# Up pairs of a hybrid layer's MLP: w_hi meets [x_hi|x_lo] as one 512-column operand, GpSimd adds the halves of the results

## The chip, the cores and the metric

The kernel is one program for one core of a Trainium2 chip. Its metric is the device time of one execution in microseconds. Before the change the median of three runs is 804.97 us (804.44 to 805.31). The engines are called as the profile calls them: PE is TensorE (PEld its weight loads), ACT is ScalarE, DVE is VectorE, POOL is GpSimd, SP is the sync engine, which issues DMAs.

## The reference

One layer of a streaming encoder on 512 tokens of width 1024: a hybrid mixer, and then an MLP with a squared ReLU. Only the first half of the MLP, the up projection, is touched.

```python
def sq_relu_mlp(h, w_up, w_down):
    return jnp.square(jax.nn.relu(h @ w_up)) @ w_down
    ...
    h = rms_norm(x, g_pre_mlp[l]) * (1.0 + sc_f) + sh_f
    y = sq_relu_mlp(h, w_mlp_up[l], w_mlp_down[l])
    x = x + gt_f * rms_norm(y, g_post_mlp[l])
```

`w_up` is 1024 x 4096 and `w_down` 4096 x 1024, all in float32.

## The kernel before

**Precision by splitting.** Each float32 operand is split into a high and a low part in the type fp32r, and a product is three matmuls (helper `mm3`, L444 to L448): high by high, high weight by low activation, low weight by high activation. ACT makes the high parts by copying, DVE the low parts by subtracting.

**The up projection.** The 32 column blocks of `w_up` are worked off in two ways. The first four (`NCONV`) are plain (`up_first`). The other 28 form 14 pairs (`NPAIR`), and each pair is a 2 x 2 block product in the manner of Strassen and Winograd, with seven products instead of eight. The rows of `w_up` are halved, the two column blocks of the pair are the second dimension, and the 512 tokens are halved into 256 (`TOK`). The seven weight operands of a pair (`wop_hi`, `wop_lo`) are four quarters or sums of quarters, which DVE forms in `sums`; the activation operands are quarters of `h2` or the four combinations `tx`. One product (`product`) is four blocks of 128 rows, each by `mm3`: 12 matmuls of 256 columns. A pair is 84 matmuls, and PE takes the products in the order A11, A12, S2, S1, S3, S4, A22.

**The results.** The products accumulate in three PSUM banks (`R1`, `R2`, `R3`), of which the 256 columns of `0:TOK` are used, and two sets of three banks alternate. Several products share `R1`, so its content is copied out between them: ACT copies `p1_sb` after A11, `u2_sb` after S2, and from `R2` `p5_sb` after S1. DVE adds the copies to what stands in PSUM: C11 and C12 into `cf[:, 0]`, C22 into `c22_sb`. C21 stays in `R1`. ACT then takes ReLU and Square (`hidden_f1`, `hidden_f2`), with scale -1 for the second block, and writes `hid`.

**The order of the work** is written by hand, once for each engine, in a function `pair(n, b, more)` that `over_pairs` calls for the 14 pairs (ten of them in a hardware loop). Each engine works its own list off in order; semaphores tie them. PE's third product waits for `p1_copied`, its fifth for `u2_copied`, its sixth for `p5_copied`, its seventh for `c22_ready`. ACT does ReLU and Square of the pair before at the beginning of a pair, ahead of `p1_sb`. SP loads `up_raw` for pair n (four DMAs of 256 KB) once the low parts of pair n - 2 are done.

**POOL's list.** The down projection uses the same scheme, and its weight sums are formed in DRAM. POOL issues them as 32 pieces (`sum_piece`), from the middle of the kernel on: a DMA that writes the start value, a wait for it, a DMA that adds the second value, and ahead of the next piece a wait for that.

```python
            def sum_piece(n):
                dst, start, more = pieces[n]
                wait(pool, sums_in, sums_count(n))
                pool.dma_start(dst, start).then_inc(sums_in, 16)
                pool.wait_ge(sums_in, sums_count(n) + 16)
                pool.dma_start(dst, more, accum_op=ALU.add).then_inc(sums_in, 16)
```

Of the kernel before, what the change touches and what calls it, by code (L numbers as in the profile page):

```python
# [5 lines left out]
def hybrid_layer_kernel(nc, x, c, w_mod, b_mod, g_pre_mix, g_post_mix, w_in, conv_a_w, conv_a_b,  # L6
# [69 lines left out]
    with ctx:  # L76
# [48 lines left out]
        h2_hi = at("h2_hi", [P, 2, NB, TOK], O_YB, f32r)  # L125
        h2_lo = at("h2_lo", [P, 2, NB, TOK], O_YB + 16 * KIB, f32r)
# [47 lines left out]
        tx_hi = [at(f"tx_hi{i}", [P, NB // 2, TOK], off, f32r)  # L174
                 for i, off in enumerate((O_HM, O_HM + 4 * KIB, O_MB, O_MB + 8 * KIB))]
        tx_lo = [at(f"tx_lo{i}", [P, NB // 2, TOK], off, f32r)
                 for i, off in enumerate((O_HM + 8 * KIB, O_HM + 12 * KIB, O_MB + 4 * KIB, O_MR))]
# [516 lines left out]
        def _(pool):  # L694
# [46 lines left out]
            for n in range(len(pieces)):  # L741
                sum_piece(n)


        @block.scalar
        def _(act):
# [288 lines left out]

            def hidden_f1(n):
                act.wait_ge(c12_ready, n + 1)
                A(cf[:, 0, :], cf[:, 0, :], ACT.Relu).then_inc(cf1_relu, 1)
                act.wait_ge(cf1_relu, n + 1)
                A(hid[:, ds(NCONV + 2 * n, 1), :], cf[:, 0:1, :], ACT.Square).then_inc(hid_ready, 1)  # L1040
# [16 lines left out]
            def down_hi(i):  # L1057
# [131 lines left out]
        def _(dve):  # L1189
# [348 lines left out]
            def pair(n, b, more):  # L1538
# [18 lines left out]
                wait(dve, cf2_relu, 2 * n)  # L1557
                V.tensor_tensor(c22_sb[:, :], p5_sb[:, :], ps[:, R1[b], 0:TOK], ALU.add).then_inc(c22_ready, 1)
# [7 lines left out]
                V.tensor_tensor(cf[:, 0, TOK:SEQ], u2_sb[:, :], ps[:, R2[b], 0:TOK], ALU.add).then_inc(c12_ready, 1)  # L1566
# [101 lines left out]
        def _(pe):  # L1668
# [244 lines left out]
            def pair(n, b, more):
# [3 lines left out]
                wait(pe, cf2_relu, 2 * n - 3)  # L1917
                product(OP_A11, *h11, R1[b], True, True)
# [3 lines left out]
                product(OP_A12, *h21, R3[b], True, True)  # L1922
# [18 lines left out]
                product(OP_A22, tx_hi[TX4], tx_lo[TX4], R1[b], False, True)  # L1941
# [67 lines left out]
```

## Time and profile before

| | |
|---|---|
| median of three runs | 804.97 us (804.44 to 805.31) |
| the profiled execution | 805.0 us, span 803.4 us |
| granted clock of TensorE, mean | 0.994 |
| PE busy | 793.8 us (99%) |
| DVE busy | 566.2 us (70%) |
| ACT busy | 475.8 us (59%) |
| POOL busy | 81.5 us (10%) |

In the table by windows a row has the stretch, its length, the busy time and number of instructions of PE, PEld, DVE, ACT and POOL, the granted clock (1.00 is full speed), the DMA share and GB/s. Matmuls overlap in the records, so the sum of their durations is more than PE's busy time; what one costs is the distance from its start to the start of the next. Waits of the instructions that only issue DMAs are shown as idle time ahead of them. Line numbers are those of the kernel before, unless said otherwise.

### The profile page before, as it was taken

To read this page: it belongs to the slowest core of one execution; us is meant where nothing else is said; L and a number is where in the kernel's file an instruction comes from. 1 tells how busy PE (TensorE), PEld (TensorE's weight loads), DVE (VectorE), ACT (ScalarE), POOL (GpSimd) and SP (SyncE) were. 2 spreads that over 40 slices of the span, in tenths; PEclk is the share of its full clock that TensorE was granted. 3 is DMA by queue.
4 is the path that set the end of the run, shared out by engine and by line. 5 is a ranking of instruction groups with operands and counts; after the bars stand their busy time and mean duration, and the time that the engine had idled before them with its cause. 6 is when DMAs were issued, how large, how long until landed. Compare 5 with 4: busy or idle time off the path is not lost.

```text
span 803.4 us, 12177 instructions
## 1 busy us (share of the span) xinstructions
PE 793.8 (99%) x4196; PEld 686.3 (85%) x4196; DVE 566.2 (70%) x714; ACT 475.8 (59%) x682; POOL 81.5 (10%) x94
## 2 busy tenths in 40 slices
PE   8999999999999999999999999999999999999996
PEld 8888788888888888888888889999999988888885
DVE  4776666666676556555587479877777598887778
ACT  6457777766664434444233566666666665555654
POOL 1540000001111011111111111101110000000000
PEclk8999999999999999999999999999999999999999
DMA  9961433327589999999977866778775495665502
GB/s 321 347 178 36 111 112 111 111 85 207 141 222 320 265 244 290 261 277 265 274 195 234 211 136 153 164 203 195 176 196 139 142 364 186 199 197 181 199 1 104
DMA packets 150949, 155.73 MB, mean 194 GB/s; under 512 B 5868, under 2 KB 118660, under 8 KB 150660
## 3 DMA queue, kind: packets, MB, share of 16 engines
q1 hardware_dynamic: 139300, 121.71, 49.2%
q0 software_dynamic: 11552, 33.57, 19.6%
q8 instruction: 20, 0.33, 0.2%
q14 instruction: 13, 0.11, 0.0%
q10 hardware_dynamic: 64, 0.02, 0.0%
HBM read 153.18 MB, written 35.65 MB: 235 GB/s over the span
## 4 chain that ended last, share of the span: by engine, by line
PE 97%; DVE 1%; DMA 0%; issue 0%; ACT 0%; ACTq 0%; DVEq 0%
PE ps L446 31%; PE ps L448 31%; PE ps L447 31%; PE ps L1684 1%; DVE xs L1631 1%; PE ps L1705 0%; DMA erows<-in_b_mod_dram 0%; DVE y L1621 0%; PE ps L1849 0%; PE ps L1692 0%; PE ps L1718 0%; DVE w_lo L1570 0%; PE ps L1822 0%; PE ps L1821 0%; PE ps L1731 0%
## 5 line engine op out<-in xcount | busy, mean ns | idle before, releaser
L446 PE MATMUL ps<-ht_hi,w_hi 128*128 128x512 f32 x448 | 175.5, 392 | 0.0
L447 PE MATMUL ps<-ht_lo,w_hi 128*128 128x512 f32 x448 | 174.7, 390 | 0.0
L448 PE MATMUL ps<-ht_hi,w_lo 128*128 128x512 f32 x448 | 174.5, 390 | 0.0
L1197 DVE TENSOR_TENSOR w_lo<-raw,w_hi 128x1024 fp32r<-128x1024 f32 x68 | 82.9, 1223 | 53.0 <-ACT w_hi L756 52.2
L446 PEld LDWEIGHTS ps<-ht_hi,w_hi 128*128 128x128 f32 x448 | 84.4, 188 | 18.6 <-issue 1.0
L448 PEld LDWEIGHTS ps<-ht_hi,w_lo 128*128 128x128 f32 x448 | 84.2, 188 | 17.8
L447 PEld LDWEIGHTS ps<-ht_lo,w_hi 128*128 128x128 f32 x448 | 84.2, 188 | 17.4
L756 ACT ACTIVATE w_hi<-raw 128x1024 fp32r<-128x1024 f32 x68 | 71.1, 1051 | 36.3 <-PE ps L448 24.5
L446 PE MATMUL ps<-w_hi,hd_hi 128*128 128x512 f32 x224 | 87.3, 390 | 0.0
L448 PE MATMUL ps<-w_hi,hd_lo 128*128 128x512 f32 x224 | 87.2, 389 | 0.0
L447 PE MATMUL ps<-w_lo,hd_hi 128*128 128x512 f32 x224 | 87.2, 389 | 0.0
L446 PE MATMUL ps<-tx_hi,wop_hi 128*128 128x256 f32 x224 | 63.4, 283 | 0.0
L447 PE MATMUL ps<-tx_lo,wop_hi 128*128 128x256 f32 x224 | 63.4, 283 | 0.0
L448 PE MATMUL ps<-tx_hi,wop_lo 128*128 128x256 f32 x224 | 63.4, 283 | 0.0
L1055 ACT ACTIVATE hd_hi<-hid 128x1024 fp32r<-128x1024 f32 x28 | 29.7, 1060 | 54.1 <-PE ps L448 54.1
L1575 DVE TENSOR_TENSOR hd_lo<-hid,hd_hi 128x1024 fp32r<-128x1024 f32 x28 | 34.3, 1225 | 27.0 <-ACT hd_hi L1055 27.0
L446 PEld LDWEIGHTS ps<-w_hi,hd_hi 128*128 128x128 f32 x224 | 42.0, 188 | 9.0 <-DVE w_lo L1570 0.2
L447 PEld LDWEIGHTS ps<-w_lo,hd_hi 128*128 128x128 f32 x224 | 42.0, 188 | 8.7
L448 PEld LDWEIGHTS ps<-w_hi,hd_lo 128*128 128x128 f32 x224 | 42.0, 188 | 8.7
L734 POOL DMA_DIRECT2D w_dn_sums<-in_w_mlp_down_dram x32 | 33.3, 1040 | 155.9 <-DMA w_dn_sums<-w_dn_sums 78.1
L1387 DVE SCALAR_TENSOR_TENSOR modb<-modraw,c_act,modb 128x512 f32 (+1 forms) x64 | 47.9, 748 | 1.4 <-DMA modraw<-in_w_mod_dram 0.2
L446 PE MATMUL ps<-h_hi,wop_hi 128*128 128x256 f32 x168 | 47.5, 283 | 0.0
(255 smaller groups left out, 1716.3 us busy)
## 6 DMA issues: line engine op xcount, KB each, us to landing
raw<-in_w_in_dram SPq DMA_DIRECT2D x48, 512.0 KB, 5.4
w_dn_sums<-in_w_mlp_down_dram POOLq DMA_DIRECT2D x48, 512.0 KB, 6.4
modraw<-in_w_mod_dram SPq DMA_DIRECT2D x32, 512.0 KB, 5.7
up_raw<-in_w_mlp_up_dram SPq DMA_DIRECT2D x56, 256.0 KB, 5.0
raw_y<-w_dn_sums SPq DMA_DIRECT2D x24, 512.0 KB, 4.2
mod_raw<-in_w_mod_dram SPq DMA_DIRECT2D x32, 256.0 KB, 7.3
w_dn_sums<-w_dn_sums POOLq DMA_DIRECT2D x16, 512.0 KB, 4.9
raw<-in_w_mlp_down_dram SPq DMA_DIRECT2D x12, 512.0 KB, 4.8
```

The source lines that it names most:

```text
L446: nc.tensor.matmul(dst, l_hi, r_hi, start=first, stop=False, skip_group_check=chained)
L447: nc.tensor.matmul(dst, l_hi, r_lo, start=False, stop=False, skip_group_check=chained)
L448: return nc.tensor.matmul(dst, l_lo, r_hi, start=False, stop=last, skip_group_check=chained)
L734: pool.dma_start(dst, more, accum_op=ALU.add).then_inc(sums_in, 16)
L756: A(w_hi[:, slot, :], raw[:, slot, :], ACT.Copy).then_inc(w_hi_ready, 1)
L1055: A(hd_hi[:, a % 2, :, :], hid_part(upper, late, g), ACT.Copy).then_inc(hd_hi_ready, 1)
L1197: V.tensor_tensor(w_lo[:, slot, :], raw[:, slot, :], f(w_hi[:, slot, :]), ALU.subtract).then_inc(w_lo_ready, 1)
L1387: V.scalar_tensor_tensor(modb[:, ds(n * HALF, HALF)], modraw[:, j % 2, a, :], c_act[:, 2 * j + a:2 * j + a + 1], modb[:, ds(n * HALF, HALF ...
L1575: V.tensor_tensor(hd_lo[:, a % 2, :, :], hid_part(*HD_PART[p], g), f(hd_hi[:, a % 2, :, :]), ALU.subtract).then_inc(hd_lo_ready, 1)
L1631: V.scalar_tensor_tensor(xs[:, t, cs], y2[:, t % 2, cs], stat[:, t:t + 1], xs[:, t, cs], ALU.mult, ALU.add).then_inc(z_out, 1)
L1684: nc.tensor.transpose(dst, ident[:, :], ident[:, :])
```

## The change

The high and the low part of an activation operand are now addressed as one operand. The tiles `h2`, `tx01`, `tx2`, `tx3` lie where `h2_hi`, `h2_lo`, `tx_hi`, `tx_lo` lay, and a view of each takes 256 columns of the high part and 256 of the low part. A block is two matmuls: `wop_hi` by these 512 columns into both halves of a bank, and `wop_lo` by the 256 columns of the high part into the first half. A pair is 56 matmuls instead of 84.

The result of each product is therefore in two halves that have to be added. ACT's copies and DVE's sums work on 512 columns, DVE writes its sums back over `p1_sb`, `p5_sb` and `u2_sb`, and ACT also copies C21 out of `R1` (`c21_copy`). GpSimd adds the halves of the four results into `cf` (`whole`), and counts them in `cf1_sum` and `cf2_sum`. ReLU takes both token halves in one instruction for each block. Of POOL's 32 pieces 21 stay ahead of the pairs; the other 11 are put into pairs 0 to 10, between the adds. PE's waits for `cf2_relu` become waits for `c21_copied`.

The diff, cut to its core; C22 and C12 of DVE are changed as C11 is, and the calls of `product` only pass the joined operands:

```diff
-        h2_hi = at("h2_hi", [P, 2, NB, TOK], O_YB, f32r)
-        h2_lo = at("h2_lo", [P, 2, NB, TOK], O_YB + 16 * KIB, f32r)
+        h2 = at("h2", [P, 2, 2, NB, TOK], O_YB, f32r)
+        h2_hi, h2_lo = h2[:, 0], h2[:, 1]
...
-        p1_sb = at("p1_sb", [P, TOK], O_MR + 4 * KIB)
-        u2_sb = at("u2_sb", [P, TOK], O_MR + 5 * KIB)
-        p5_sb = at("p5_sb", [P, TOK], O_MR + 6 * KIB)
-        c22_sb = at("c22_sb", [P, TOK], O_MR + 7 * KIB)
+        p1_sb = at("p1_sb", [P, 2 * TOK], O_RING + 14 * KIB)
+        u2_sb = at("u2_sb", [P, 2 * TOK], O_MR + 4 * KIB)
+        p5_sb = at("p5_sb", [P, 2 * TOK], O_MR + 6 * KIB)
+        c21_sb = at("c21_sb", [P, 2 * TOK], O_RING + 30 * KIB)
...
-            for n in range(len(pieces)):
+            EARLY_SUMS = 21
+            for n in range(EARLY_SUMS):
                 sum_piece(n)
+
+            def whole(dst, parts, semaphore):
+                nc.gpsimd.tensor_tensor(dst, parts[:, 0:TOK], parts[:, TOK:2 * TOK], ALU.add).then_inc(semaphore, 1)
+
+            for n in range(NPAIR):
+                b, piece = n % 2, EARLY_SUMS + n
+                if piece < len(pieces):
+                    dst, start, more = pieces[piece]
+                    pool.wait_ge(sums_in, sums_count(piece))
+                    pool.dma_start(dst, start).then_inc(sums_in, 16)
+                wait(pool, hid_ready, NCONV + 2 * n - 1 if n else 0)
+                pool.wait_ge(c11_ready, n + 1)
+                whole(cf[:, 0, 0:TOK], p1_sb, cf1_sum)
+                if piece < len(pieces):
+                    pool.wait_ge(sums_in, sums_count(piece) + 16)
+                    pool.dma_start(dst, more, accum_op=ALU.add).then_inc(sums_in, 16)
+                wait(pool, hid_ready, NCONV + 2 * n if n else 0)
+                pool.wait_ge(c22_ready, n + 1)
+                whole(cf[:, 1, TOK:SEQ], p5_sb, cf2_sum)
+                pool.wait_ge(c12_ready, n + 1)
+                whole(cf[:, 0, TOK:SEQ], u2_sb, cf1_sum)
+                pool.wait_ge(c21_copied, n + 1)
+                whole(cf[:, 1, 0:TOK], c21_sb, cf2_sum)
...
+            def c21_copy(n, b):
+                wait(act, cf2_sum, 2 * n)
+                A(c21_sb[:, :], ps[:, R1[b], :], ACT.Copy).then_inc(c21_copied, 1)
+
             def hidden_f1(n):
-                act.wait_ge(c12_ready, n + 1)
+                act.wait_ge(cf1_sum, 2 * n + 2)
                 A(cf[:, 0, :], cf[:, 0, :], ACT.Relu).then_inc(cf1_relu, 1)
...
-            def hidden_f2_relu(n, b):
-
-                act.wait_ge(prod_done, PRODUCTS * n + AFTER_P4)
-                wait(act, hid_ready, NCONV + 2 * n)
-                A(cf[:, 1, 0:TOK], ps[:, R1[b], 0:TOK], ACT.Relu, scale=-1.0).then_inc(cf2_relu, 1)
-                act.wait_ge(c22_ready, n + 1)
-                A(cf[:, 1, TOK:SEQ], c22_sb[:, :], ACT.Relu, scale=-1.0).then_inc(cf2_relu, 1)
+            def hidden_f2_relu(n):
+
+                act.wait_ge(cf2_sum, 2 * n + 2)
+                A(cf[:, 1, :], cf[:, 1, :], ACT.Relu, scale=-1.0).then_inc(cf1_relu, 1)
...
                 wait(act, prod_done, PRODUCTS * n)
+                if not first:
+                    c21_copy(n - 1, 1 - b)
...
-                wait(act, c11_ready, n)
+                wait(act, cf1_sum, 2 * n - 1)
                 if first:
                     act.wait_ge(tx_f32, 4)
-                A(p1_sb[:, :], ps[:, R1[b], 0:TOK], ACT.Copy).then_inc(p1_copied, 1)
+                A(p1_sb[:, :], ps[:, R1[b], :], ACT.Copy).then_inc(p1_copied, 1)
...
-                wait(act, c12_ready, n)
-                A(u2_sb[:, :], ps[:, R1[b], 0:TOK], ACT.Copy).then_inc(u2_copied, 1)
+                wait(act, cf1_sum, 2 * n)
+                A(u2_sb[:, :], ps[:, R1[b], :], ACT.Copy).then_inc(u2_copied, 1)
...
-                wait(act, c22_ready, n)
-                A(p5_sb[:, :], ps[:, R2[b], 0:TOK], ACT.Copy).then_inc(p5_copied, 1)
+                wait(act, cf2_sum, 2 * n - 1)
+                A(p5_sb[:, :], ps[:, R2[b], :], ACT.Copy).then_inc(p5_copied, 1)
...
-                V.tensor_tensor(cf[:, 0, 0:TOK], p1_sb[:, :], ps[:, R3[b], 0:TOK], ALU.add).then_inc(c11_ready, 1)
+                V.tensor_tensor(p1_sb[:, :], p1_sb[:, :], ps[:, R3[b], :], ALU.add).then_inc(c11_ready, 1)
...
-            def product(op, x_hi, x_lo, bank, opens, closes):
+            def product(op, x, bank, opens, closes):
                 for k in range(NB // 2):
                     cs = slice(k * P, (k + 1) * P)
-                    last = mm3(ps[:, bank, 0:TOK], wop_hi[:, op, cs], wop_lo[:, op, cs], x_hi[:, k, :], x_lo[:, k, :],
-                               opens and k == 0, closes and k == NB // 2 - 1, True)
+                    nc.tensor.matmul(ps[:, bank, :].rearrange("p (a n) -> p a n", a=2), wop_hi[:, op, cs], x[:, :, k, :],
+                                     start=opens and k == 0, stop=False, skip_group_check=True)
+                    last = nc.tensor.matmul(ps[:, bank, 0:TOK], wop_lo[:, op, cs], x[:, 0, k, :],
+                                            start=False, stop=closes and k == NB // 2 - 1, skip_group_check=True)
                 last.then_inc(prod_done, 1)
```

On POOL, in the middle of the up pairs, stood before only the DMAs of the pieces, each with a wait for the one ahead of it:

```order
L734 DMA w_dn_sums<-in_w_mlp_down_dram 256x1x512 [waits sums_in]
L732 DMA w_dn_sums<-w_dn_sums 16x8192 [waits sums_in]
L734 DMA w_dn_sums<-in_w_mlp_down_dram 256x1x512 [waits sums_in]
L732 DMA w_dn_sums<-w_dn_sums 16x8192 [waits sums_in]
L734 DMA w_dn_sums<-in_w_mlp_down_dram 256x1x512 [waits sums_in]
L732 DMA w_dn_sums<-w_dn_sums 16x8192 [waits sums_in]
```

In the changed kernel these are POOL's rows of two pairs; `p1_sb`, `p5_sb`, `u2_sb` and `c21_sb` are the halved results of C11, C22, C12 and C21:

```order
L757 DMA w_dn_sums<-in_w_mlp_down_dram 256x1x512 [waits sums_in]
L750 TENSOR_TENSOR cf_134<-p1_sb_130 128x256 [waits c11_ready,hid_ready]
L763 DMA w_dn_sums<-in_w_mlp_down_dram 256x1x512 [waits sums_in]
L750 TENSOR_TENSOR cf_134<-p5_sb_132 128x256 [waits c22_ready,hid_ready]
L750 TENSOR_TENSOR cf_134<-u2_sb_131 128x256 [waits c12_ready]
L750 TENSOR_TENSOR cf_134<-c21_sb_133 128x256 [waits c21_copied]
L757 DMA w_dn_sums<-w_dn_sums 16x8192 [waits sums_in]
L750 TENSOR_TENSOR cf_134<-p1_sb_130 128x256 [waits c11_ready,hid_ready]
L763 DMA w_dn_sums<-in_w_mlp_down_dram 256x1x512 [waits sums_in]
L750 TENSOR_TENSOR cf_134<-p5_sb_132 128x256 [waits c22_ready,hid_ready]
L750 TENSOR_TENSOR cf_134<-u2_sb_131 128x256 [waits c12_ready]
L750 TENSOR_TENSOR cf_134<-c21_sb_133 128x256 [waits c21_copied]
```

Four adds with waits of their own now stand among the two DMAs of each piece.

On ACT, before, a pair in the straight part behind the loop (pair 12) begins with the high part for A22, then ReLU and Square of the pair before, the copy of `p1_sb` and the high parts of the next pair:

```order
L1034 ACTIVATE wop_hi_131<-up_raw_133 128x512 [waits prod_done]
L1038 ACTIVATE cf_140<-cf_140 128x512 [waits c12_ready]
L1040 ACTIVATE hid_59<-cf_140 128x512 [waits cf1_relu]
L1093 ACTIVATE p1_sb_136<-ps 128x256 [waits c11_ready,prod_done]
L1023 ACTIVATE wop_hi_131<-up_raw_133 128x1024 [waits up_raw_in1,prod_done]
```

In the changed kernel the same stretch is:

```order
L1066 ACTIVATE c21_sb_133<-ps 128x512 [waits cf2_sum,prod_done]
L1062 ACTIVATE wop_hi_125<-up_raw_127 128x512
L1070 ACTIVATE cf_134<-cf_134 128x512 [waits cf1_sum]
L1072 ACTIVATE hid_59<-cf_134 128x512 [waits cf1_relu]
L1127 ACTIVATE p1_sb_130<-ps 128x512 [waits cf1_sum,prod_done]
L1051 ACTIVATE wop_hi_125<-up_raw_127 128x1024 [waits up_raw_in1,prod_done]
```

The copy of C21 is new at its head, the copies are twice as wide, and ReLU waits for POOL's `cf1_sum` instead of DVE's `c12_ready`.

## Rows read from the trace of the kernel before

**Rows 1.** what bounds the kernel: engine busy and the chain, from the page

```profile
PE 793.8 (99%) x4196; PEld 686.3 (85%) x4196; DVE 566.2 (70%) x714; ACT 475.8 (59%) x682; POOL 81.5 (10%) x94
...
PE 97%; DVE 1%; DMA 0%; issue 0%; ACT 0%; ACTq 0%; DVEq 0%
```

**Rows 2.** windows: length, busy of PE, PEld, DVE, ACT, POOL, then clock, DMA

```profile
526.00:536.00 10.00, 10.00 (x86) 10.00 (x85) 8.05 (x11) 6.93 (x13) 1.04 (x1) 1.00 0.70 159
```

**Rows 3.** timeline of PE (start us, duration us, instruction), up pairs and their end

```profile
553.81 0.28 PE L446 MATMUL ps<-h_hi,wop_hi 128*128 128x256 f32 x1
...
563.89 0.28 PE L446 MATMUL ps<-h_hi,wop_hi 128*128 128x256 f32 x1
...
644.65 0.47 PE L446 MATMUL ps<-w_hi,hd_hi 128*128 128x512 f32 x1
```

**Rows 4.** timeline of PE, 512-column matmuls of the mixer stage, 14 apart

```profile
299.78 0.39 PE L447 MATMUL ps<-ht_lo,w_hi 128*128 128x512 f32 x1
...
302.95 0.39 PE L446 MATMUL ps<-ht_hi,w_hi 128*128 128x512 f32 x1
```

**Rows 5.** timeline of ACT at the start of a pair

```profile
554.01 0.63 ACT L1034 ACTIVATE wop_hi<-up_raw 128x512 fp32r<-128x512 f32 x1 [0.30 <-PE ps L448]
554.55 0.62 ACT L1038 ACTIVATE cf<-cf 128x512 f32<-128x512 f32 x1
555.32 0.63 ACT L1040 ACTIVATE hid<-cf 128x512 f32 x1 [0.15 <-ACT cf L1038]
555.86 0.36 ACT L1093 ACTIVATE p_sb<-ps 128x256 f32<-128x256 f32 x1
```

**Rows 6.** timeline of DVE: a 128x256 sum with PSUM, and a 128x512 difference

```profile
508.35 0.41 DVE L1551 TENSOR_TENSOR cf<-p_sb,ps 128x256 f32<-128x256 f32 x1
...
554.88 0.69 DVE L1535 TENSOR_TENSOR wop_lo<-up_raw,wop_hi 128x512 fp32r<-128x512 f32 x1
```

**Rows 7.** timeline of POOL: DMAs that it issues, and its idle time before them

```profile
498.57 0.68 POOL L732 DMA_DIRECT2D w_dn_sums<-in_w_mlp_down_dram  x1 [5.63 <-DMA w_dn_sums<-in_w_mlp_down_dram]
...
509.21 0.51 POOL L732 DMA_DIRECT2D w_dn_sums<-w_dn_sums  x1 [5.25 <-DMA w_dn_sums<-in_w_mlp_down_dram]
...
521.35 0.51 POOL L732 DMA_DIRECT2D w_dn_sums<-w_dn_sums  x1 [6.09 <-DMA w_dn_sums<-in_w_mlp_down_dram]
...
536.50 0.52 POOL L732 DMA_DIRECT2D w_dn_sums<-w_dn_sums  x1 [8.20 <-DMA w_dn_sums<-in_w_mlp_down_dram]
...
560.37 0.52 POOL L732 DMA_DIRECT2D w_dn_sums<-w_dn_sums  x1 [5.75 <-DMA w_dn_sums<-in_w_mlp_down_dram]
565.09 1.05 POOL L734 DMA_DIRECT2D w_dn_sums<-in_w_mlp_down_dram  x1 [4.20 <-DMA w_dn_sums<-w_dn_sums]
572.88 0.51 POOL L732 DMA_DIRECT2D w_dn_sums<-w_dn_sums  x1 [6.74 <-DMA w_dn_sums<-in_w_mlp_down_dram]
577.25 1.04 POOL L734 DMA_DIRECT2D w_dn_sums<-in_w_mlp_down_dram  x1 [3.86 <-DMA w_dn_sums<-w_dn_sums]
586.15 0.51 POOL L732 DMA_DIRECT2D w_dn_sums<-w_dn_sums  x1 [7.85 <-DMA w_dn_sums<-in_w_mlp_down_dram]
590.92 1.04 POOL L734 DMA_DIRECT2D w_dn_sums<-in_w_mlp_down_dram  x1 [4.26 <-DMA w_dn_sums<-w_dn_sums]
597.39 0.51 POOL L732 DMA_DIRECT2D w_dn_sums<-w_dn_sums  x1 [5.43 <-DMA w_dn_sums<-in_w_mlp_down_dram]
```

**Rows 8.** timeline of SP: the first of a pair's loads

```profile
555.84 0.37 SPq L655 DMA_DIRECT2D up_raw<-in_w_mlp_up_dram  x1
```

**Rows 9.** groups of POOL by line: xcount, busy us, mean ns, idle

```profile
L704 POOL TENSOR_TENSOR w_lo<-raw,w_hi 128x768 fp32r<-128x768 f32 x8 | 14.7, 1845 | 16.5 <-ACT w_hi L780 16.5
...
L709 POOL TENSOR_TENSOR ht_lo<-xnt,ht_hi 128x512 fp32r<-128x512 f32 x7 | 9.1, 1297 | 11.5 <-ACT ht_hi L788 11.3
```

**Rows 10.** table by windows, first microseconds of the kernel

```profile
4.00:6.00 2.00, 0.94 (x5) 0.49 (x4) 0.00 (x0) 1.99 (x3) 0.00 (x0) 1.00 1.03 394
...
16.00:18.00 2.00, 2.00 (x11) 2.00 (x12) 0.49 (x4) 0.56 (x2) 1.41 (x1) 0.50 1.06 301
```

More of the change, by code:

```diff
@@ L173, in hybrid_layer_kernel @@
         tx = at("tx", [P, 4, NB // 2 * TOK], O_HT + 16 * KIB)
[L174 to L177, printed above, removed]
+        tx01 = at("tx01", [P, 2, 2, NB // 2, TOK], O_HM, f32r)
+        tx2 = at("tx2", [P, 2, NB // 2, TOK], O_MB, f32r)
+        tx3 = at("tx3", [P, 3, NB // 2, TOK], O_MB + 8 * KIB, f32r)
+        tx_both = [tx01[:, :, 0], tx01[:, :, 1], tx2[:, :], tx3[:, 0::2]]
+        tx_hi = [part[:, 0] for part in tx_both]
+        tx_lo = [part[:, 1] for part in tx_both]
         wop_hi = at("wop_hi", [P, PRODUCTS, QUAD], O_RING, f32r)
@@ L1034, in op_hi_a22 @@
                 A(wop_hi[:, OP_A22, :], up_raw[:, b, 1, :], ACT.Copy).then_inc(wop_hi_ready, 1)
+            def c21_copy(n, b):
+                wait(act, cf2_sum, 2 * n)
+                A(c21_sb[:, :], ps[:, R1[b], :], ACT.Copy).then_inc(c21_copied, 1)
             def hidden_f1(n):
[L1037 removed]
+                act.wait_ge(cf1_sum, 2 * n + 2)
                 A(cf[:, 0, :], cf[:, 0, :], ACT.Relu).then_inc(cf1_relu, 1)
[L1039 removed]
+                act.wait_ge(cf1_relu, 2 * NPAIR if isinstance(n, int) and n == NPAIR - 1 else 2 * n + 1)
                 A(hid[:, ds(NCONV + 2 * n, 1), :], cf[:, 0:1, :], ACT.Square).then_inc(hid_ready, 1)
@@ L1556, in pair @@
                 dve.wait_ge(p5_copied, n + 1)
-                wait(dve, cf2_relu, 2 * n)
-                V.tensor_tensor(c22_sb[:, :], p5_sb[:, :], ps[:, R1[b], 0:TOK], ALU.add).then_inc(c22_ready, 1)
+                V.tensor_tensor(p5_sb[:, :], p5_sb[:, :], ps[:, R1[b], :], ALU.add).then_inc(c22_ready, 1)
                 if more:
@@ L1565, in pair @@
                 dve.wait_ge(u2_copied, n + 1)
-                V.tensor_tensor(cf[:, 0, TOK:SEQ], u2_sb[:, :], ps[:, R2[b], 0:TOK], ALU.add).then_inc(c12_ready, 1)
+                V.tensor_tensor(u2_sb[:, :], u2_sb[:, :], ps[:, R2[b], :], ALU.add).then_inc(c12_ready, 1)
             def split_lo_down(i):
@@ L1916, in pair @@
                 pe.wait_ge(wop_lo_ready, SPLITS * n + 1)
-                wait(pe, cf2_relu, 2 * n - 3)
-                product(OP_A11, *h11, R1[b], True, True)
+                wait(pe, c21_copied, n - 1)
+                product(OP_A11, h11, R1[b], True, True)
                 if isinstance(n, int) and n == 1:
@@ L1921, in pair @@
                 wait(pe, c11_ready, n - 1)
-                product(OP_A12, *h21, R3[b], True, True)
+                product(OP_A12, h21, R3[b], True, True)
                 pe.wait_ge(wop_lo_ready, SPLITS * n + 2)
@@ L1926, in pair @@
                     pe.wait_ge(tx_lo_ready, 2)
-                product(OP_S2, tx_hi[TX2], tx_lo[TX2], R1[b], False, True)
+                product(OP_S2, tx_both[TX2], R1[b], False, True)
                 wait(pe, c12_ready, n - 1)
-                product(OP_S1, tx_hi[TX1], tx_lo[TX1], R2[b], True, True)
+                product(OP_S1, tx_both[TX1], R2[b], True, True)
                 pe.wait_ge(wop_lo_ready, SPLITS * n + 3)
@@ L1933, in pair @@
                     pe.wait_ge(tx_lo_ready, 3)
-                product(OP_S3, tx_hi[TX3], tx_lo[TX3], R1[b], False, True)
+                product(OP_S3, tx_both[TX3], R1[b], False, True)
                 pe.wait_ge(p5_copied, n + 1)
-                product(OP_S4, *h22, R2[b], False, True)
+                product(OP_S4, h22, R2[b], False, True)
                 pe.wait_ge(wop_lo_ready, SPLITS * n + 4)
@@ L1940, in pair @@
                     pe.wait_ge(tx_lo_ready, 4)
-                product(OP_A22, tx_hi[TX4], tx_lo[TX4], R1[b], False, True)
+                product(OP_A22, tx_both[TX4], R1[b], False, True)
             over_pairs(pe, pair)
```

27 lines of the change are left out of this document (16 added, 11 removed).

## The prediction

> **What bounds the kernel now.** I read the page first. TensorE (PE) is busy for 99% of the span and holds 97% of the chain that ended last [rows 1], so only what shortens or interrupts PE's own stream can move the end. Then I took the table by windows for a stretch of the up pairs: in 10 us ACT is busy for 6.93, DVE for 8.05 and POOL for 1.04, at a granted clock of 1.00 [rows 2]. The three helpers have room in it, if their work can be shared out freely. Whether it can is a matter of order, so I went on to the timelines of PE [rows 3, 4], ACT [rows 5], DVE [rows 6] and above all POOL [rows 7], and looked in each for the distance from one start to the next, not for the busy time.
>
> In PE's timeline two products over `h2` begin each pair. From the start of one pair (553.81) to the same place in the next (563.89) are 10.08 us for 84 matmuls, so 0.120 us each, with no gap [rows 3]. The stage ends at 644.65, where the first matmul of the down stage stands [rows 3]. With 14 pairs of 10.08 us it began at 503.5.
>
> **PE's part of the change: less by 5.3 us.** A 512-column matmul of this operand type stands 0.2264 us from the next (302.95 - 299.78 = 3.17 us for 14) [rows 4], against 0.120 for 256 columns [rows 3]. Twice 256 columns in one instruction thus cost 13.6 ns less than in two. A block was 3 x 0.120 = 0.360 us and becomes 0.2264 + 0.120 = 0.3464. There are 14 pairs x 7 products x 4 blocks = 392, so 392 x 0.0136 = 5.3 us, and a pair is 9.70 us, a product 1.386. That the 512 columns come from two pieces of memory is not in the trace: it may cost nothing or, at most, all of the 13.6 ns. As the next parts show, PE waits in most pairs anyway, so this bound moves the end by less than 2 us.
>
> The Trainium skill ("TensorE: Matmul & The Clock Gate", section "Wait — 56ns, not 53.3ns?") puts the fixed part of a matmul at full clock at about 2.5 ns beyond its columns. By that figure, an estimate from the page, merging would bring 392 x 2.5 ns = 1 us; the rows of this case do not agree, as they have 13.6 ns, and the measurement decides.
>
> **ACT's part: PE waits 0.4 us in every pair.** The third product needs ACT's copy `p1_sb`. Before, ACT begins a pair 0.20 us after PE does (554.01), with `wop_hi`, ReLU, Square and the copy, which ends at 555.86 + 0.36 = 556.22; PE needs it at 553.81 + 2.88 = 556.69 [rows 3, 5]. The spare time is 0.47 us. Now a copy `c21_sb` of 128x512 goes ahead of them (0.54 us, the spacing of 554.01 and 554.55), and `p1_sb` is itself 128x512 (0.62 by the nearest rows, against 0.36) [rows 5]. The chain is 0.20 + 0.54 + 0.54 + 0.77 + 0.54 + 0.62 = 3.21 us, and PE now comes at 2 x 1.386 = 2.77: it waits 0.44, and with a copy from PSUM possibly a little quicker I take 0.4. Over 14 pairs that is 5.6 us, which alone takes the 5.3 back: a pair that nothing else holds is 10.1 us. This lengthening also covers the wider copies and sums. DVE's three sums go from 128x256 (0.41) to 128x512 (0.69 by a row of that size) [rows 6]: 0.84 us a pair, into the 1.95 us that DVE has free in 10 [rows 2]. Uncovered they would cost 14 x 0.84 = 11.8 us.
>
> **POOL's part: the wait that takes over.** POOL had only one thing to do here: piece after piece of the weight sums in DRAM. Each piece is two DMAs, a start (L732) and an accumulating one (L734), and POOL's queue stands still until each has landed. Issue to next issue, a whole piece takes (597.39 - 509.21) / 7 = 12.60 us on average in this stage. The shortest is 509.21 - 498.57 = 10.64, the longest 536.50 - 521.35 = 15.15 [rows 7]. Nobody waited for it.
>
> Now 21 pieces stay ahead and 11 are put between the sums of pairs 0 to 10. In POOL's row the order is: start DMA n, add of C11, accumulating DMA n (waits until the start has landed), adds of C22, C12 and C21, start DMA n+1 (waits until the accumulation has landed). Behind each waiting DMA stand adds for which ACT waits: ReLU and Square of pair n need the C12 add, and they stand in ACT's queue ahead of `p1_sb` of pair n+1, for which PE waits. So one pair can't take less than one piece, and a piece takes more than the 10.1 us of a pair in every cycle that I have.
>
> Which cycle? The loads `up_raw` (four of 256 KB, of which the first is at 555.84 [rows 8]) follow the low part of `wop`, 2 us into a pair. In the new order PE's pair starts just ahead of the accumulating DMA, so those loads run beside it each time. The accumulation with a load begun right behind it is the one at 565.09, which took 572.88 - 565.09 = 7.79 us; the start DMAs near it took 565.09 - 560.37 = 4.72, 577.25 - 572.88 = 4.37 and 590.92 - 586.15 = 4.77, on average 4.6 [rows 7]. I take 7.8 + 4.6 = 12.4 us. The bounds are 10.64 and 15.15.
>
> **The sum.** The first C11 sum of DVE starts at 508.35 [rows 6] and takes 0.69, POOL's add 0.75. That add is not in the trace at this size: 128x768 takes 1845 ns and 128x512 takes 1297 [rows 9], so 2.14 ns a column and 0.75 us at 256; bounds are 0.4 and 1.3, and each add counts only a few times, since it lies within the wait for DMAs. So the first accumulating DMA is issued at 509.8 (its start landed long before), and the eleventh at 509.8 + 10 x 12.4 = 633.8. From there: issue 1.04 [rows 7], two adds 1.5, ReLU and Square 0.77 + 0.54, copy 0.62, so PE's third product of pair 11 at 638.3; its last five products 6.9; pairs 12 and 13 at 10.1 each, as POOL has no DMA left: the stage ends at 665.4 instead of 644.65. That is +20.8 us. Behind it nothing changes: the last Square has the first two groups of the down stage (48 matmuls x 0.2264 = 10.9 us) as its cover, against some 6 us for the copy, adds and activations. The profiled execution took 805.0 us (span 803.4), the median of the runs 804.97, so the forecast is **826 us**. PE's own 5.3 us are in it, but only the last pairs and the first two can keep them.
>
> The Trainium skill ("GPSIMD Engine Reference", section "Specifications") says that GpSimd shares its SBUF interfaces with VectorE and suffers when VectorE reads two SBUF inputs, as it does for most of this stage. If the adds took 1.3 us instead of 0.75 by that, two of them would lie in the closing stretch, for +1.1 us once, and 0.55 us more in pairs that wait for no DMA. No row of POOL in this stage shows a compute instruction, so the trace neither agrees nor disagrees.
>
> **The rivals.**
>
> *Quick pieces.* Slower pairs bring fewer `up_raw` loads per microsecond, so pieces may run like the fastest, 10.64 us. Then the eleventh accumulation is 17.6 us earlier, and the time 808.4. Against it: the loads now meet the accumulation every time.
>
> *POOL never holds PE* (the change does nothing but parts one and two): -5.3 + 5.6, so 805.3. It would need a piece to take under 10.1 us; of the cycles shown none does.
>
> *Faster.* If `c21_sb` and the wide copy cost ACT so little that `p1_sb` is there at 2.77 us, and POOL's pieces hide, all of the 5.3 us is kept: 799.7. The point from which it decides is a chain of 2.77 us instead of 3.21, and a piece of under 9.70 us instead of 10.64 at best. Rows against both.
>
> *Slow pieces or a falling clock.* At 15.15 us for each piece the time is 826 + 27.5 = 853.5. PE is idle for 12.4 - 9.7 = 2.7 us in each held pair. Early in the kernel PE was busy for only 0.94 of 2 us at clock 1.00, and later at 0.50 although busy [rows 10]. At 0.50 a product costs 1.386 us more; the idle time absorbs two such products a pair. If four ran so, nine pairs would cost 9 x 2.8 = 25 us more, 851.
>
> **How the numbers follow.** Pieces of 11 to 13.3 us, which is 812 to 835: 82%. Quick pieces, 805.5 to 811: 7%. POOL not holding PE: 3%. Faster: 3%. Over 835: 5%. The range 811 to 835 follows from cycles of 10.9 to 13.3 (each 0.1 us is 1 us). What a measurement of this kernel can tell from no change is about 0.2%, or 1.6 us. Faster 0.03, within it 0.04, slower 0.93.
>
> **What would show it.** In the trace after: 512-column matmuls 0.226 and 256-column ones 0.120 us apart; PE idle some 2.7 us ahead of the third product from pair 2 or 3 to pair 11, released by ACT's `p1_sb`; ACT idle ahead of its ReLU, released by POOL; POOL idle only for DMAs, starts 12.4 us apart; the last three pairs about 10.1 us. The forecast fails if pieces land in under 10.1 us, or if the clock falls in the pairs.

## The result and the profile after

The changed kernel takes 828.94 us (median of 4 runs, 828.01 to 830.01), the kernel before, measured beside it, 805.14 (804.44 to 805.57). The ratio is 1.0297 with a 95% interval of 1.0279 to 1.0315: slower by 23.8 us. The profiled execution took 829.08 us with a span of 827.4, against 805.0 and 803.4 before, so its difference is 24.0 us. The forecast was 826, in a range of 811 to 835.

The page of the changed kernel, its busy times and its chain that ended last, which answer to [rows 1]:

```profile
PE 800.0 (97%) x3804; PEld 668.9 (81%) x3804; DVE 605.3 (73%) x714; ACT 490.8 (59%) x682; POOL 137.6 (17%) x150
...
PE 78%; issue 7%; DVE 6%; ACT 4%; POOL 3%; DMA 1%; ACTq 0%; DVEq 0%; SPq 0%; POOLq 0%
```

PE's share of the chain fell from 97% to 78%. "Issue", DVE, ACT and POOL have come in: PE now waits for a loop of other engines. The list of waits over the up pairs names the loop (waiting engine, tile and line, what it waited for, us in total, times, longest):

```profile
POOL w_dn_sums L763 <- DMA w_dn_sums<-w_dn_sums: 28.6, 8, 3.9
POOL w_dn_sums L757 <- DMA w_dn_sums<-in_w_mlp_down_dram: 27.9, 9, 4.2
...
PE ps L1938 <- ACT p_sb L1127: 15.6, 12, 2.9
...
ACT cf L1070 <- POOL cf L750: 11.8, 9, 2.6
```

Read from the bottom to the top it is the path of the forecast: ACT's ReLU waits for POOL's adds, PE for ACT's `p1_sb`, and POOL waits for the DMAs of its pieces. One turn of it in POOL's timeline, against [rows 7] (start us, us, instruction, idle time before it and what ended it):

```profile
568.34 0.54 POOL L757 DMA_DIRECT2D w_dn_sums<-w_dn_sums  x1 [3.24 <-DMA w_dn_sums<-in_w_mlp_down_dram]
569.41 1.05 POOL L750 TENSOR_TENSOR cf<-p_sb 128x256 f32<-128x256 f32 x1 [0.53 <-DVE p_sb L1585]
574.41 1.05 POOL L763 DMA_DIRECT2D w_dn_sums<-in_w_mlp_down_dram  x1 [3.95 <-DMA w_dn_sums<-w_dn_sums]
575.05 1.19 POOL L750 TENSOR_TENSOR cf<-p_sb 128x256 f32<-128x256 f32 x1
575.75 1.17 POOL L750 TENSOR_TENSOR cf<-u_sb 128x256 f32<-128x256 f32 x1
576.44 1.16 POOL L750 TENSOR_TENSOR cf<-c_sb 128x256 f32<-128x256 f32 x1
581.18 0.54 POOL L757 DMA_DIRECT2D w_dn_sums<-w_dn_sums  x1 [3.59 <-DMA w_dn_sums<-in_w_mlp_down_dram]
```

The start DMA is issued at 568.34, the C11 add runs, and then the queue is still for 3.95 us until the start has landed (574.41). The adds of C22, C12 and C21 come out in one burst behind it, 0.7 us apart. All three inputs were there when their turn came; the last of them, C21's copy on ACT, started at 574.04. On ACT and PE the same turn goes on:

```profile
574.54 0.62 ACT L1062 ACTIVATE wop_hi<-up_raw 128x512 fp32r<-128x512 f32 x1
576.95 0.63 ACT L1070 ACTIVATE cf<-cf 128x512 f32<-128x512 f32 x1 [1.79 <-POOL cf L750]
577.72 0.63 ACT L1072 ACTIVATE hid<-cf 128x512 f32 x1
578.25 0.58 ACT L1127 ACTIVATE p_sb<-ps 128x512 f32<-128x512 f32 x1
```

```profile
578.88 0.79 PE L1938 MATMUL ps<-tx,wop_hi 128*128 128x512 f32 x1 [2.19 <-ACT p_sb L1127]
```

ReLU starts at 576.95, just as the C12 add ends (575.75 + 1.17 = 576.92), Square and the copy follow, and PE starts its third product at 578.88, after 2.19 us of nothing.

Two groups of DVE in the pairs show what I had not put into the sum (xcount | busy us, mean ns):

```profile
L1566 DVE TENSOR_TENSOR wop_lo<-sums,wop_hi 128x1024 fp32r<-128x1024 f32 x14 | 26.2, 1873 | 1.2 <-ACT wop_hi L1059 0.6
...
L1571 DVE TENSOR_TENSOR wop_lo<-up_raw,wop_hi 128x512 fp32r<-128x512 f32 x14 | 18.5, 1320 | 1.3 <-ACT wop_hi L1062 1.2
...
L1599 DVE TENSOR_TENSOR u_sb<-u_sb,ps 128x512 f32<-128x512 f32 x14 | 9.5, 679 | 0.0
```

The same subtractions took 1224 and 685 ns in the pairs before ([rows 6] has one of 0.69). They are now 1873 and 1320. The sum that reads PSUM, L1599, is at 679 ns, although an add of POOL lies beside it in several pairs. The means hide a spread: beside a burst of adds one subtraction takes 2.5 to 4.1 us, as here:

```profile
562.24 3.96 DVE L1566 TENSOR_TENSOR wop_lo<-sums,wop_hi 128x1024 fp32r<-128x1024 f32 x1 [0.16 <-ACT wop_hi L1059]
```

### The profile page after: what moved, and what is told of

The parts are those of the page before. It is cut to its first block, busy times and chain, and to the rows that moved or that the text cites. A ratio compares the mean times of both kernels' runs of the same rounds, so it can differ in the third digit from the quotient of the medians.

```text
span 827.4 us, 11457 instructions
## 1 busy us (share of the span) xinstructions
PE 800.0 (97%) x3804; PEld 668.9 (81%) x3804; DVE 605.3 (73%) x714; ACT 490.8 (59%) x682; POOL 137.6 (17%) x150
## 4 chain that ended last, share of the span: by engine, by line
PE 78%; issue 7%; DVE 6%; ACT 4%; POOL 3%; DMA 1%; ACTq 0%; DVEq 0%; SPq 0%; POOLq 0%
PE ps L450 23%; PE ps L451 23%; PE ps L452 23%; PE ps L1938 5%; PE ps L1940 2%; POOL cf L750 2%; PE ps L1717 1%; DVE sums L1489 1%; POOL w_dn_sums L763 1%; ACT wop_hi L1059 1%; ACT p_sb L1127 1%; DVE w_lo L1603 1%; DVE hd_lo L1608 1%; DMA graw<-in_w_gate_i_dram 1%; DMA erows<-in_b_mod_dram 1%
## 5 line engine op out<-in xcount | busy, mean ns | idle before, releaser
L1938 PE MATMUL ps<-tx,wop_hi 128*128 128x512 f32 x224 | 86.8, 423 | 15.9 <-ACT p_sb L1127 15.6
L1938 PEld LDWEIGHTS ps<-tx,wop_hi 128*128 128x128 f32 x224 | 44.9, 200 | 31.5 <-ACT p_sb L1127 17.2
L1940 PE MATMUL ps<-tx,wop_lo 128*128 128x256 f32 x224 | 65.2, 291 | 0.0
L1938 PE MATMUL ps<-h,wop_hi 128*128 128x512 f32 x168 | 60.0, 396 | 0.0
L1940 PE MATMUL ps<-h,wop_lo 128*128 128x256 f32 x168 | 46.9, 279 | 0.0
```

Source lines behind the costliest of these rows:

```text
L1938: nc.tensor.matmul(ps[:, bank, :].rearrange("p (a n) -> p a n", a=2), wop_hi[:, op, cs], x[:, :, k, :], start=opens and k == 0, stop=False ...
L1940: last = nc.tensor.matmul(ps[:, bank, 0:TOK], wop_lo[:, op, cs], x[:, 0, k, :], start=False, stop=closes and k == NB // 2 - 1, skip_group_ ...
```

## The experiments

All ratios are to the kernel before, measured beside each run on the same chip (805.3 to 805.5 us). A time compared across runs on different chips is uncertain by a few tenths of a microsecond.

### The pieces taken out, and the pieces issued differently

The first removes POOL's DMAs from the pairs. The part of the down weights' sums that it leaves out is named in its expectation.

```diff
-                if piece < len(pieces):
-                    dst, start, more = pieces[piece]
-                    pool.wait_ge(sums_in, sums_count(piece))
-                    pool.dma_start(dst, start).then_inc(sums_in, 16)
...
-                if piece < len(pieces):
-                    pool.wait_ge(sums_in, sums_count(piece) + 16)
-                    pool.dma_start(dst, more, accum_op=ALU.add).then_inc(sums_in, 16)
```

> The changed kernel without the 11 pieces of weight sums that stand between POOL's adds (22 DMAs left out, the down stage reads older sums in their place, so the output is not the reference's). Theory 1, POOL's waits for DMAs hold each pair: with them gone PE waits only for ACT's chain, pairs of 10.1 to 10.6 us instead of 12.4, and the time is 806 to 812. Theory 2, POOL's adds themselves are the brake, since DVE's subtractions beside them take 1.5 to 1.9 us instead of 1.22 and the adds 1.15 instead of 0.75: then the time stays above 820.

Measured: 811.77 us, ratio 1.0080 (1.0063 to 1.0097). The second keeps every transfer and changes only when POOL waits:

```diff
                 whole(cf[:, 0, 0:TOK], p1_sb, cf1_sum)
-                if piece < len(pieces):
-                    pool.wait_ge(sums_in, sums_count(piece) + 16)
-                    pool.dma_start(dst, more, accum_op=ALU.add).then_inc(sums_in, 16)
+                if piece <= len(pieces):
+                    pool.wait_ge(sums_in, sums_count(piece) - 16 * (n > 0))
+                if 0 < n and piece <= len(pieces):
+                    pool.dma_start(pieces[piece - 1][0], pieces[piece - 1][2], accum_op=ALU.add).then_inc(sums_in, 16)
+                if piece < len(pieces):
+                    pool.dma_start(pieces[piece][0], pieces[piece][1]).then_inc(sums_in, 16)
```

> The changed kernel with the same 11 pieces in the same pairs, but POOL issues the accumulating DMA of one piece and the start of the next together, once a pair behind the C11 add, and waits for both a pair later. Theory 1, the wait of POOL's queue is the price and not the transfers: as without the pieces, 807 to 813. Rival, the transfers slow the loads or the adds whatever the order: above 820.

Measured: 811.44 us, ratio 1.0080 (1.0061 to 1.0098). The two agree within 0.4 us, and each is known to about 1.4. So the transfers themselves cost nothing that these runs can tell, and the waits that stood in front of the adds cost 828.94 - 811.44 = 17.5 us. The waits are settled as the main cause. Both kernels have pairs of 10.3 us, though, not the 10.1 of my sum, and stay 6 us above the kernel before instead of level with it.

### The merged matmul alone

```diff
-                    last = mm3(ps[:, bank, 0:TOK], wop_hi[:, op, cs], wop_lo[:, op, cs], x_hi[:, k, :], x_lo[:, k, :],
-                               opens and k == 0, closes and k == NB // 2 - 1, True)
+                    nc.tensor.matmul(ps[:, bank, :].rearrange("p (a n) -> p a n", a=2), wop_hi[:, op, cs], x[:, :, k, :],
+                                     start=opens and k == 0, stop=False, skip_group_check=True)
+                    last = nc.tensor.matmul(ps[:, bank, 0:TOK], wop_lo[:, op, cs], x[:, 0, k, :],
+                                            start=False, stop=closes and k == NB // 2 - 1, skip_group_check=True)
```

> The kernel before with nothing but the merged matmul: w_hi meets [x_hi|x_lo] as 512 columns, and ACT and DVE go on reading the first half only (the product of w_hi with x_lo is computed but not added). Theory 1: 392 blocks cost 13.6 ns less each, pairs of 9.70 us, 799.8 us, ratio 0.9934. Rival: the operand in two pieces, or a fixed part of only 2.5 ns a matmul, brings 1 us or nothing: 804 to 805.

Measured: 801.05 us, ratio 0.9948 (0.9931 to 0.9965); the profiled execution took 799.94. PE's timeline from the start of one pair to the next:

```profile
561.72 0.39 PE L1907 MATMUL ps<-h,wop_hi 128*128 128x512 f32 x1
...
571.43 0.39 PE L1907 MATMUL ps<-h,wop_hi 128*128 128x512 f32 x1
```

9.71 us where the sum had 9.70 from [rows 3] and [rows 4]. A block of two matmuls takes 9.71 / 28 = 0.347 us. The operand in two pieces costs nothing that can be seen here. This is also the most that the idea can bring: all further work has to hide.

### POOL's adds beside DVE

> As without the pieces, and each of POOL's 56 adds is a copy of the first half (one input instead of two; the second half is not added). Theory: two SBUF inputs of POOL against two of DVE slow both; with one input DVE's 128x1024 subtractions are back at 1.22 us and the time is 1 to 4 us below the kernel with adds and no pieces. Rival: any POOL instruction slows DVE alike, and the time is the same within 0.5 us.

```diff
-                nc.gpsimd.tensor_tensor(dst, parts[:, 0:TOK], parts[:, TOK:2 * TOK], ALU.add).then_inc(semaphore, 1)
+                nc.gpsimd.tensor_copy(out=dst, in_=parts[:, 0:TOK]).then_inc(semaphore, 1)
```

Measured: 809.41 us, ratio 1.0052 (1.0035 to 1.0069), so 2.4 us below the kernel with adds and no pieces. The same group of DVE, first with POOL's adds and then with its copies:

```profile
L1561 DVE TENSOR_TENSOR wop_lo<-sums,wop_hi 128x1024 fp32r<-128x1024 f32 x14 | 22.9, 1632 | 1.7 <-ACT wop_hi L1054 1.2
```

```profile
L1561 DVE TENSOR_TENSOR wop_lo<-sums,wop_hi 128x1024 fp32r<-128x1024 f32 x14 | 19.0, 1355 | 1.7 <-ACT wop_hi L1054 1.1
```

From 1632 to 1355 ns, but not to 1.22 us: the copy slows DVE less than the add, and still slows it. The time fell as the theory had it, the duration only in part. The number of inputs is not shown to be the reason, as the copy is also shorter:

```profile
565.12 0.41 POOL L752 COPY cf<-u_sb 128x256 f32<-128x256 f32 x1 [0.40 <-DVE u_sb L1594]
```

It takes 0.41 us where an undisturbed add takes 0.74, so it holds DVE up for less time in any case.

Then POOL's adds were cut to 16 columns from pair 1 on, with all waits kept, and crossed with a second edit: on ACT the copy of `p1_sb` goes ahead of ReLU and Square of the pair before.

```diff
                 op_hi_a22(n, b)
-                if not first:
-                    hidden_f1(n - 1)
                 act.wait_ge(prod_done, PRODUCTS * n + AFTER_P1)
...
                 A(p1_sb[:, :], ps[:, R1[b], :], ACT.Copy).then_inc(p1_copied, 1)
+                if not first:
+                    hidden_f1(n - 1)
```

> The kernel with the pieces' DMAs issued together and waited for a pair later, and on ACT the copy of p1_sb ahead of ReLU and Square of the pair before. Theory 1: the copy is then done 2.2 us into a pair, PE's wait of 0.4 to 0.45 us in each pair goes and with it 5 to 6 us, 805 to 806.5, where DVE (about 9.8 us of work in a pair beside POOL's adds) is next. Rival: DVE already sets the pair of 10.3 us, ACT's order changes nothing, 811.

> The kernel with the pieces' DMAs issued together; from pair 1 on POOL's adds take 16 of 256 columns (the other 240 columns of each result are not added, so the output is not the reference's), all waits stay. Theory 1: DVE's subtractions return to 1.22 and 0.69 us, but ACT's chain still sets the pair at about 10.2 us, so only the end of the stage and the first pairs gain: 808.5 to 810.5. Rival: the contention of POOL and DVE is what lengthens the pairs from 9.7 to 10.3 us, 803 to 805.

> Both: POOL's adds of 16 columns from pair 1 on (240 columns left out), and ACT's copy of p1_sb ahead of ReLU and Square. Theory 1: nothing but PE is left in the pairs, 9.71 us each, as with the merged matmul alone: 801 to 802.5. Rival, a further wait (C21 copied out, banks) keeps the pairs above 9.9 us: 804 or more.

| both with the pieces issued together | adds of 256 columns | adds of 16 columns |
|---|---|---|
| ACT's order as in the change | 811.44 (1.0080) | 809.35 (1.0047) |
| copy of `p1_sb` first | 804.82 (0.9992, 0.9983 to 1.0002) | 802.43 (0.9970, 0.9955 to 0.9986) |

ACT's order is worth 6.6 and 6.9 us, the width of the adds 2.1 and 2.4. The two add up within the uncertainty, so they are separate costs, and ACT's chain is the larger. The contention does not set the pair of 10.3 us: with adds of 16 columns and the order kept the pairs are still 10.3. With both gone the time is 1.4 us from the merged matmul alone. What DVE goes through beside an add can be seen one instruction at a time, here with the pieces issued together; DVE's timeline and then POOL's:

```profile
576.24 1.75 DVE L1565 TENSOR_TENSOR wop_lo<-sums,wop_hi 128x1024 fp32r<-128x1024 f32 x1 [0.16 <-ACT wop_hi L1058]
577.91 1.22 DVE L1570 TENSOR_TENSOR wop_lo<-up_raw,wop_hi 128x512 fp32r<-128x512 f32 x1
...
584.51 1.22 DVE L1560 TENSOR_TENSOR wop_lo<-sums,wop_hi 128x1024 fp32r<-128x1024 f32 x1
585.65 0.68 DVE L1598 TENSOR_TENSOR u_sb<-u_sb,ps 128x512 f32<-128x512 f32 x1
```

```profile
576.16 0.74 POOL L750 TENSOR_TENSOR cf<-u_sb 128x256 f32<-128x256 f32 x1
577.17 1.41 POOL L750 TENSOR_TENSOR cf<-c_sb 128x256 f32<-128x256 f32 x1 [0.27 <-ACT c_sb L1065]
...
584.75 1.58 POOL L750 TENSOR_TENSOR cf<-p_sb 128x256 f32<-128x256 f32 x1 [0.47 <-DVE p_sb L1590]
```

The two take turns. POOL's add at 576.16 is first and runs its 0.74 us, and the subtraction of 576.24 takes 1.75 us, 0.53 more than 1.22. The next add (577.17) starts inside that subtraction and takes 1.41 us: up to the end of the subtraction (577.99) and 0.6 us more. The subtraction behind it (577.91) in turn takes 1.22 us instead of 0.69. At 584.51 DVE is first: it has its 1.22 us, and the add of 584.75 takes 1.58, to 586.33. In the last 0.68 us of it DVE does the sum of 585.65, with an operand in PSUM, and neither waits for the other. So in these rows an add of 0.7 us and a subtraction with both operands in SBUF run one after the other, whichever began first, and an add and a sum that reads PSUM run together.

### The adds inside the held loop

> The changed kernel with POOL's list in its own order, DMA waits between the adds, and adds of 16 columns from pair 1 on (240 left out). Theory 1: the pieces still set the pairs at 12.4 us, only the one-time shares of the adds go (two adds and the end of the stage): 825 to 828. Rival: the slow adds and the slowed DVE are a part of the cycle: below 822.

Measured: 824.13 us, ratio 1.0232 (1.0215 to 1.0249), so 4.8 us below the changed kernel: under the range of my theory and above the rival's. POOL's timeline says where:

```profile
579.01 0.54 POOL L758 DMA_DIRECT2D w_dn_sums<-w_dn_sums  x1 [3.42 <-DMA w_dn_sums<-in_w_mlp_down_dram]
...
583.73 1.05 POOL L764 DMA_DIRECT2D w_dn_sums<-in_w_mlp_down_dram  x1 [3.92 <-DMA w_dn_sums<-w_dn_sums]
...
590.27 0.54 POOL L758 DMA_DIRECT2D w_dn_sums<-w_dn_sums  x1 [4.26 <-DMA w_dn_sums<-in_w_mlp_down_dram]
```

In this run a start DMA and its landing take 583.73 - 579.01 = 4.72 us, and the ten of the stage 5.12 on average, against 5.70 in the changed kernel. The ten accumulating halves take 6.80 against 6.68. From the first to the eleventh accumulating DMA are 11.91 us a cycle instead of 12.38, which is 10 x 0.46 = 4.6 of the 5.9 us between the two profiled executions. Another 1.0 us is gained once, behind the eleventh (the down stage begins 32.5 us after it instead of 33.6).

It is tempting to say that a 256-column add lengthens the DMA issued just ahead of it: of the eight pieces that start from `w_dn_sums` in the changed kernel, the four with the C11 add directly behind the issue have start halves of 4.8 to 5.1 us, and the four with the add 0.8 to 1.1 us behind it, as at 568.34 above, 5.6 to 6.1. The rows do not show it as the cause. In the four long ones SP also issues the four loads of `up_raw` at that moment, between 1.6 us ahead of the start DMA and 0.4 behind it. In the short ones the last load was issued 1.0 us or more ahead of it. SP's row (x4: the four loads) for one long case (568.34) of the changed kernel, and for the start DMA of 579.01 in the run with small adds:

```profile
567.07 2.04 SPq L659 DMA_DIRECT2D up_raw<-in_w_mlp_up_dram  x4
```

```profile
573.85 2.35 SPq L659 DMA_DIRECT2D up_raw<-in_w_mlp_up_dram  x4
```

And the kernel before, with no add anywhere, has a long start half when such loads meet it. SP's row and POOL's, the issue of the start DMA being at 597.39 in [rows 7]:

```profile
596.16 2.04 SPq L655 DMA_DIRECT2D up_raw<-in_w_mlp_up_dram  x4
```

```profile
603.27 1.03 POOL L734 DMA_DIRECT2D w_dn_sums<-in_w_mlp_down_dram  x1 [5.36 <-DMA w_dn_sums<-w_dn_sums]
```

That start half took 603.27 - 597.39 = 5.88 us. The loads do not explain every case: there the eight such halves range from 4.4 to 5.9 us, one of 5.9 (521.35) has loads only from 4.1 us behind its issue, and one of 4.8 (586.15) has them right behind it. A way by which wide adds bring the loads to the start DMA can be read from the rows. SP's loads wait for the low parts. The subtraction of 562.24, shown with the result, takes 3.96 us beside three adds, so the last low part starts at 566.12 and the loads go out from 567.07, into the start DMA of 568.34. With small adds the same subtraction takes 1.23 us and the loads are out 2.8 us ahead. No run moved the loads alone, so this stays an argument from the traces.

### The boundary to the down stage, and a kernel below both

With the copy first, the last matmul of the pairs and the first of the down stage stand 1.1 us apart:

```profile
642.03 0.28 PE L1939 MATMUL ps<-tx,wop_lo 128*128 128x256 f32 x1
643.13 0.47 PE L450 MATMUL ps<-w_hi,hd_hi 128*128 128x512 f32 x1 [0.82 <-issue]
```

```diff
                 if more:
                     act.wait_ge(prod_done, PRODUCTS * n + AFTER_P2)
                     op_hi_a1(n + 1, 1 - b)
+                else:
+                    down_hi(0)
...
                 if more:
                     sum_4(n + 1, 1 - b)
                     op_lo_a1(n + 1, 1 - b)
+                else:
+                    split_lo_down(0)
```

Both calls are taken out of their later places.

> The kernel with the pieces' DMAs issued together and the p1_sb copy first; in the last pair ACT and DVE split the first chunk of the down weights right behind the second product, where both sit idle, instead of behind the fifth. Theory: the down stage began 1.0 us behind the last matmul of the pairs since DVE's low part of the first hidden group came late; that gap goes, 803.5 to 804.2, ratio about 0.998. Rival: the gap is PE's own restart or the later groups are late instead: 804.8 as without it.

Measured: 803.15 us (8 runs, 802.35 to 803.86), ratio 0.9975 (0.9965 to 0.9986), just under the forecast. The gap is gone:

```profile
641.77 0.28 PE L1941 MATMUL ps<-tx,wop_lo 128*128 128x256 f32 x1
641.88 0.40 PE L450 MATMUL ps<-w_hi,hd_hi 128*128 128x512 f32 x1
```

This kernel computes all that the reference does and is below both: 2.2 us below the kernel before, 25.8 below the changed one.

### What stays open

> The changed kernel without the 11 pieces beside the pairs (older sums are read in their place, the output is not the reference's) and with the p1_sb copy first. Question: in the version with both edits the 512-column matmul takes 0.233 us instead of 0.2267, and pairs 9.9 us. Theory, the DMAs of the pieces slow PE's reading: here 9.7 us a pair, 802 us. Rival, it comes from elsewhere (POOL's adds, the wide reads of PSUM): 9.9 us, 804 to 805.

Measured: 804.71 us, ratio 0.9993 (0.9984 to 1.0002), pairs of 9.90 us. The theory falls: without any DMA of a piece a block of two matmuls still takes 9.90 / 28 = 0.354 us on average, instead of 0.347. The granted clock is 1.00 in these stretches. With the small adds the pairs took 9.9 us up to 592.69 (the first 10.1) and 9.7 behind it in the same execution, with the same wide copies and sums on both sides, and that kernel's seven runs fall into 801.4 to 802.4 and 804.2 to 804.4. The extra 0.2 us a pair, 2.7 us in all, has no cause that these runs show.

## Why the prediction was right, point by point

- **PE's part, -5.3 us: right.** The merged matmul alone measured 9.71 us a pair, and 5.1 us between the two profiled executions, 4.5 between the medians. Inside a block the two distances were not the 0.226 and 0.120 us that I named as a sign, but 0.230 and 0.117, with the same sum.
- **ACT's part, +5.6 us: right in kind, too small.** PE does wait for `p1_sb` in every pair without DMAs. But the pair became 10.3 us, not 10.1: about 0.4 us of waiting, 0.1 more for the restart (the first matmul of the third product is 0.34 us from the next instead of 0.23), and the slower blocks, whose cause stays open. Undoing this part alone brought 6.6 us.
- **POOL's part: right, and the cause of the loss.** 17.5 us by the run with the DMAs issued together. The cycle was forecast as 12.4 us; from 510.60 to 634.36 are 10 cycles of 12.38. Its two halves were both wrong and cancelled: I chose 4.6 us for the start and 7.8 for the accumulation, and the means are 5.70 and 6.68. The step that missed is the overlap: I had the `up_raw` loads meet the accumulation every time. Only one accumulation had them right behind its issue, the one of 537.71, and it took 7.37 us:

```profile
538.66 2.49 SPq L659 DMA_DIRECT2D up_raw<-in_w_mlp_up_dram  x4
```

  The others took 6.4 to 6.8, and in six of the ten cycles the loads met the start half instead, which took 5.6 to 7.4 there. A right sum of two wrong terms is luck as far as the 0.02 us go. The pairs were also not held evenly, as the forecast of 2.7 us of idle time in each had it: pairs 2 to 11 took 10.4 to 15.6 us.
- **The adds.** 0.75 us was right for an add that meets no subtraction of DVE; most took 1.05 to 1.7. I had bounded this at 1.3 and called it a one-time cost in the held pairs. The run with small adds shows 4.6 us through the cycle as well: that step missed, and by which way the adds reach the cycle is not shown.
- **The end of the stage.** PE's third product of pair 11 was forecast at 638.3 and started at 638.82. The down stage was forecast at 665.4 and began at 667.94: pair 12 was 10.14 us as assumed, but pair 13 was 11.8. "Behind it nothing changes" was wrong too: the 49th matmul of the down stage is 24.0 us later than before and its first one 23.3, so 0.7 us more was lost in its first 48 matmuls, where PE waits once for a low part of DVE (L1603). These 3.2 us make up the difference between 826 and 829.08, the profiled execution.
- **The clock.** It did fall in the held pairs, as one rival allowed, and three times, from 541.2, 578.8 and 616.3, each time within 1.1 us of the end of one of PE's longest waits (2.0 to 2.9 us); a fourth such wait, of 2.1 us up to 603.12, had no fall. The table by windows has a stretch with the first fall, one without, and the other two falls:

```profile
534.00:544.00 10.00, 7.05 (x34) 5.70 (x34) 9.87 (x11) 5.01 (x8) 3.16 (x4) 0.86 0.63 142
554.00:564.00 10.00, 9.71 (x56) 8.18 (x55) 9.68 (x10) 7.37 (x11) 3.92 (x7) 1.00 0.68 184
...
578.90:582.20 3.30, 3.30 (x10) 2.82 (x11) 3.27 (x5) 1.23 (x2) 1.00 (x2) 0.51 1.07 270
616.40:619.70 3.30, 3.30 (x13) 2.82 (x12) 1.44 (x2) 1.12 (x2) 1.29 (x2) 0.50 1.27 379
```

  The granted clock was 0.5, the lower of its two levels (1.2 GHz), for 13.7 us in all. The three pairs in it are the longest, 15.6, 13.7 and 13.6 us, but POOL's cycles around the three falls (537.71 to 549.87, 574.41 to 586.25, 610.31 to 622.01) took 12.2, 11.8 and 11.7 us, none above the mean of 12.38. So the idle time took the slow stretches up, as that rival's slack of two products said.
- **The Trainium skill.** "GPSIMD Engine Reference" (section "Specifications") has the shared SBUF interfaces and the case of two SBUF inputs. The runs agree: DVE's two-SBUF subtractions grew by 0.53 us beside an add, and the sum with an operand in PSUM stayed at 0.68 beside one. A copy with one input slowed the subtractions too, to 1355 ns on average. "TensorE: Matmul & The Clock Gate" (section "Wait — 56ns, not 53.3ns?") has 2.5 ns as a matmul's fixed part; the merged matmul gained 13 ns a block in these fp32r matmuls, and the measurement decides.

## What to carry to other kernels

Before work goes to an idle engine, look at what that engine waits for, not at how busy it is: POOL was 10% busy, and in this stage its queue stood in waits for DMAs for some 11 of every 12.6 us. A DMA whose landing must be awaited on a queue with compute belongs behind a full period of other work: issue now, wait one turn later, which here brought 17.5 of 24 us back with the same transfers. And where a wide copy lengthens a chain that had 0.47 us to spare, first put the one instruction that PE needs ahead of those that it doesn't.

## What the runs showed of the hardware that I had not expected

- An add of POOL on 128x256 in SBUF and a DVE instruction with two SBUF operands run in turns: +0.53 us on DVE (1.22 to 1.75, 0.69 to 1.22), or up to 1.6 us instead of 0.74 on POOL. Beside a burst of three adds one subtraction took up to 4.1 us. With one operand in PSUM DVE's instruction stayed at 0.68 beside an add.
- The way of a start DMA from issue to landing went with the loads issued near it: in the changed kernel 4.8 to 5.1 us where the last of four 256 KB loads was issued 1.0 us or more ahead of it, 5.6 to 6.1 where the four went out around its issue. The kernel before has the same pattern in part (5.88 us with the loads, 4.72 without, and two of eight that do not fit), and no run moved the loads alone.
- PE has two paces at a granted clock of 1.00 within one execution: 0.347 and 0.353 us for a block of a 512-column and a 256-column matmul. The cause is open.
